# A hybrid decoder step on one core: out-projection with tokens on the output partitions, and a last down-projection that ends token tile by token tile

**Profile.** The page is one execution under the profiler, slowest core; times in us unless marked ns, Lnnn a source line. Parts: engine busy times, 40 slices in busy tenths (PEclk is TensorE's granted clock), DMA queues, the critical chain, the costliest instruction groups (busy, mean ns, idle before and its releaser), DMA issues.

```text
span 2175.6 us, 33086 instructions
## 1 busy us (share of the span) xinstructions
PE 1977.8 (91%) x12942; PEld 1667.2 (77%) x12942; DVE 737.5 (34%) x992; ACT 640.1 (29%) x882; POOL 402.1 (18%) x407
## 2 busy tenths in 40 slices
PE   5988988687999996999998985899999999999995
PEld 2777776456787775777777884799999999999994
DVE  3634334452544552111113226413122231322245
ACT  5545345232333331111012222322222222222232
POOL 2212012131111211111000214130211303022100
PEclk9999999798999997999999995999999999999996
DMA  7101101693011112223221312111111111111122
GB/s 268 50 12 41 49 15 32 207 338 114 20 59 49 38 31 89 78 87 102 81 77 39 130 29 82 40 49 39 48 44 43 48 39 48 39 48 47 41 102 83
DMA packets 144650, 156.35 MB, mean 72 GB/s; under 512 B 9361, under 2 KB 120626, under 8 KB 143426
## 3 DMA queue, kind: packets, MB, share of 16 engines
q1 hardware_dynamic: 124256, 92.59, 13.8%
q0 software_dynamic: 17312, 55.89, 7.8%
q10 hardware_dynamic: 3010, 6.90, 0.8%
HBM read 139.58 MB, written 15.76 MB: 71 GB/s over the span
## 4 chain that ended last, share of the span: by engine, by line
PE 39%; issue 37%; DVE 8%; POOL 7%; POOLq 3%; ACT 3%; DMA 2%; DVEq 1%; PEld 1%; ACTq 0%; PEldq 0%; SPq 0%
PE psum L268 23%; POOL work L709 6%; PE psum L1846 6%; PE psum L1592 2%; POOLq L687 2%; DVE work L1303 2%; PE psum L1605 1%; DVE nmax L1145 1%; PE psum L1673 1%; ACT work L834 1%; DMA work<-in_cache_v 1%; DVE work L1382 1%; PE psum L1821 1%; PE psum L1667 1%; ACT work L845 1%
## 5 line engine op out<-in xcount | busy, mean ns | idle before, releaser
L268 PE MATMUL psum<-h_hi,w_hi 128*128 128x288 f32 (+1 forms) x2016 | 455.3, 335 | 33.1 <-DVEq L1429 12.6
L268 PE MATMUL psum<-h_lo,w_hi 128*128 128x288 f32 (+1 forms) x2016 | 446.9, 330 | 0.0
L268 PE MATMUL psum<-h_hi,w_lo 128*128 128x288 f32 (+1 forms) x2016 | 446.3, 330 | 0.0
L268 PEld LDWEIGHTS psum<-h_hi,w_hi 128*128 128x128 f32 x2016 | 307.0, 190 | 75.0 <-issue 38.0
L255 DVE TENSOR_TENSOR w_lo<-w_raw,w_hi 128x1024 fp32r<-128x1024 f32 x116 | 182.2, 1570 | 452.7 <-ACT w_hi L251 445.2
L268 PEld LDWEIGHTS psum<-h_lo,w_hi 128*128 128x128 f32 x2016 | 307.8, 190 | 30.4
L268 PEld LDWEIGHTS psum<-h_hi,w_lo 128*128 128x128 f32 x2016 | 306.8, 189 | 30.4
L709 POOL TENSOR_TENSOR work<-work 128x1088 f32<-128x1088 f32 x56 | 142.4, 2543 | 508.5 <-ACTq L984 508.5
L1927 PE MATMUL psum<-u_hi,w_hi 128*128 128x288 f32 (+1 forms) x768 | 168.7, 328 | 0.0
L1927 PE MATMUL psum<-u_lo,w_hi 128*128 128x288 f32 (+1 forms) x768 | 168.7, 328 | 0.0
L1927 PE MATMUL psum<-u_hi,w_lo 128*128 128x288 f32 (+1 forms) x768 | 168.7, 328 | 0.0
(11 more groups left out here) (327 smaller groups left out, 2077.4 us busy)
## 6 DMA issues: line engine op xcount, KB each, us to landing
w_raw<-in_w_in SPq DMA_DIRECT2D x44, 512.0 KB, 3.9
work<-in_cache_k SPq DMA_DIRECT2D x64, 256.0 KB, 6.1
work<-in_cache_v POOLq DMA_DIRECT2D x64, 256.0 KB, 4.4
work<-in_ada_w POOLq DMA_DIRECT2D x32, 512.0 KB, 4.1
w_raw<-in_w_mlp_up SPq DMA_DIRECT2D x32, 512.0 KB, 4.1
w_raw<-in_w_mlp_down SPq DMA_DIRECT2D x32, 512.0 KB, 3.4
work<-in_ada_w SPq DMA_DIRECT2D x8, 1024.0 KB, 15.1
out<-work POOLq DMA_DIRECT2D x12, 512.0 KB, 3.5
```

Of the source, the lines that this page charges most:

```text
L268: last = nc.tensor.matmul(out[:, a:b], w, m[:, k, a:b], start=(k == 0 and w is wh and m is h_hi), stop=(k == KD - 1 and w is wl))
```

**Old kernel.**

| | us |
|---|---|
| median of 3 runs | 2175.11 (2173.74 to 2176.85) |
| the profiled execution | 2177.14 |
| its span, first to last instruction | 2175.6 |
| TensorE busy in the span | 1977.8 (91%) |
| VectorE, ACT, POOL busy | 737.5, 640.1, 402.1 |

**Computes.**

```python
def rmsnorm(x, w):
    r = x32 * lax.rsqrt(jnp.mean(x32 * x32, axis=-1, keepdims=True) + RMS_EPS)
    return (r * w.astype(jnp.float32)).astype(x.dtype)
...
    y = (g_h * br_h + g_f * br_f) @ lw['w_out']
...
    x = x + gt1 * rmsnorm(y, lw['n1_post'])
    h = rmsnorm(x, lw['n2_pre']) * (1.0 + sc2) + sh2
    u = jnp.square(jax.nn.relu(h @ lw['w_up'])) @ lw['w_down']
    x = x + gt2 * rmsnorm(u, lw['n2_post'])
```

**Change tried.**

**Out-projection.** Its output now has tokens on partitions: the activations are the stationary operand (128 channels x 128 tokens) and the weights move, 512 columns at a time. Tokens come in nine tiles, in the order prompt tiles 0 to 4, the 64 sample tokens, prompt tiles 5 to 7. In a first pass TensorE goes over the 8 channel tiles for the first four token tiles together, which fill PSUM's eight banks; then each other token tile follows by itself. All eight weight tiles are kept in places of their own, since the second pass reads them all again.

**Norms.** A token's squares are now summed along the free axis by ACT's accumulating square, straight from PSUM; POOL adds eps and raises one column to the power -1/2; VectorE scales by that per-token scalar and a row of channel weights in one instruction. The rows (weights times modulation, and the shift) are made per channel as before, transposed by TensorE in the last gate pair, stored to memory, and loaded back spread over partitions: 3 x 9 transfers on SP's queue, between the last weight loads (a fourth set of 9 for the last norm comes in the first MLP block). The eight transposes that bring a finished tile back to channels on partitions stand between the products of later tiles.

**First MLP units.** Units 0 and 1 are made in their three pieces of columns, in an order that lets each piece start when its token tiles are there. The first block now stands ahead of the loop.

**Last down-projection.** It makes tokens 0 to 511 for all 8 output tiles, then tokens 512 to 1087, VectorE adding each onto `yT` from PSUM. Transposes of the first four token tiles stand between products of the second group, and every tile is normed, added to x1 and stored by itself, 512 KB in one transfer.

The core of the diff (waits, names and layouts are left out where they say nothing more):

```diff
+        ORDER = [0, 1, 2, 3, 4, NT, 5, 6, 7]
...
+            def load_rows(v, row_p, row_s, landed):
+                sp.dma_start(row_p.rearrange("p (d x) -> p d x", x=P),
+                             rows_of[0, v].unsqueeze(0).broadcast_to([P, KD, P])).then_inc(landed, 16)
+                for b in range(NB):
+                    sp.dma_start(row_s[LS * b:LS * b + LS, :].rearrange("p (d x) -> p d x", x=P),
+                                 rows_of[1 + b, v].unsqueeze(0).broadcast_to([LS, KD, P])).then_inc(landed, 16)
+
+            for k in range(4):
+                load_out(k)
+            for e in order:
+                sp.wait_ge(done_of[e], 5)
+            for s in range(3):
+                load_x(s)
+            load_out(4)
+            sp.wait_ge(rows_stored, 16)
+            for v in range(3):
+                load_rows(v, rows_p[v], rows_s[v], rows_landed)
+                load_out(5 + v)
...
+            def rstd(cell, done):
+                nc.gpsimd.tensor_scalar(cell, cell, EPS, None, ALU.add)
+                pool.drain()
+                nc.gpsimd.tensor_tensor(cell, cell, half[0:cell.shape[0], 0:1], ALU.pow).then_inc(done, 1)
...
+            def add_shift(s):
+                r = token_rows(s)
+                pool.wait_ge(h2_scaled, s + 1)
+                nc.gpsimd.tensor_add(y_tok[s % 3][0:r, :], y_tok[s % 3][0:r, :],
+                                     (rows_p if r == P else rows_s)[2][0:r, :])
+                pool.drain().then_inc(h2_raw, 1)
...
+            def token_squares(s, src, ready, cell, done):
+                act.wait_ge(ready, s + 1)
+                ACTIVATE(sq_out[0:token_rows(s), :], src, ACT.Square, scale=1.0 / 32.0, accum_out=cell)
+                act.drain().then_inc(done, 1)
...
+            def y_normed(s):
+                r = token_rows(s)
+                dve.wait_ge(y_rstd, s + 1)
+                if s >= 3:
+                    dve.wait_ge(h_tr, NT + s - 2)
+                v.scalar_tensor_tensor(y_tok[s % 3][0:r, :], psum[0:r, y_out(s):y_out(s) + 1024], stat[0:r, s:s + 1],
+                                       rows_for(s)[0][0:r, :], ALU.mult, ALU.mult).then_inc(acc_read, 1)
...
+            dve.wait_ge(rows_landed, 16 * 3 * (NB + 1))
+            for s in range(3):
+                y_normed(s)
+                add_x(s)
...
+            def finish_tile(t):
+                r = P if t < NT else TS
+                dve.wait_ge(y_rstd, NT + 1 + t + 1)
...
+                v.scalar_tensor_tensor(f_tok[t % 3][0:r, :], psum[0:r, fin_at(t):fin_at(t) + 1024], stat[0:r, t:t + 1],
+                                       (post2_p if t < NT else post2_s)[0:r, :], ALU.mult, ALU.mult)
+                dve.drain().then_inc(fin_scaled, 1)
...
+                if t not in POOL_ADDS:
+                    v.tensor_add(x1_rows[t], x1_rows[t], f_tok[t % 3][0:r, :])
+                    dve.drain().then_inc(fin_ready, 1)
...
+            def out_step(s, k):
+
+                tok = slice(P * ORDER[s], P * ORDER[s] + token_rows(s))
+                for m, weights in ((h_hi, (out_hi[k], out_lo[k])), (h_lo, (out_hi[k],))):
+                    for w in weights:
+                        for a in (0, 512):
+                            last = mm(psum[0:token_rows(s), y_out(s) + a:y_out(s) + a + 512], m[:, k, tok], w[:, a:a + 512],
...
+            for k in range(KD):
+                pe.wait_ge(merged_split, k + 1)
+                pe.wait_ge(w_lo_ready, U_OUT + k + 1)
+                pe.wait_ge(w_hi_ready, U_OUT + k + 1)
+                for s in range(4):
+                    last = out_step(s, k)
...
+            half_way = {5: 1, 6: 3, 7: 5, 8: 6}
+            at_end = {4: 0, 5: 2, 6: 4}
+            for s in range(4, NT + 1):
+                pe.wait_ge(acc_read, U_OUT + (s - 3 if s < 6 else s - 1))
+                for k in range(KD):
+                    last = out_step(s, k)
...
+                    if k == 3 and s in half_way:
+                        h2_transposed(half_way[s])
+                if s in at_end:
+                    h2_transposed(at_end[s])
...
+            splits_ready(U_MLP)
+            pe.wait_ge(acc_read, U_OUT + 8)
+            pe.wait_ge(h_split, KD + 7)
+            up_piece(0, 0)
+            h2_transposed(7)
+            splits_ready(U_MLP + 1)
+            pe.wait_ge(acc_read, U_OUT + 9)
+            up_piece(1, 0)
+            pe.wait_ge(h_split, KD + 8)
+            up_piece(0, 1)
+            h2_transposed(8)
+            up_piece(1, 1)
...
+            for d in range(KD):
+                if d % 2 == 0:
+                    splits_ready(LAST + UT + d // 2)
+                if d >= 3:
+                    pe.wait_ge(fin_sum, d - 2)
+                last_down(d, first_out(d), [(0, 512, 0)], first=(d == 0)).then_inc(down_half, 1)
+            pe.wait_ge(acc_read, 3 * UT * (NMB - 1) + (ACC_MLP + UT))
+            for d in range(KD):
+                if d:
+                    pe.wait_ge(fin_sum, KD + max(d - 1, 0))
+                last_down(d, second_out(d), [(0, SIDE, 512), (SIDE, 2 * SIDE, 512 + SIDE)]).then_inc(down_half, 1)
+                if d % 2 == 0:
+                    if d == 0:
+                        pe.wait_ge(fin_sum, KD)
+                    finish_transposed(d // 2)
+            pe.wait_ge(fin_sum, 2 * KD)
+            for t in range(4, NT + 1):
+                finish_transposed(t)
```

More of the change, by code:

```diff
@@ L472, in _ @@
+            for i in range(3):
+                sp.wait_ge(x_stored[i], 16 * 2 * (NT + 1) // 3)
         @block.gpsimd
@@ L969, in mlp_block @@
+            high_part(8)
+            phase_end(act, "act", 6)
+            def mlp_block(it, first=False, last=False):
                 for j in range(UT):
-                    hi(U_MLP, 2 * UT, it, j + 1)
+                    if not (first and j == 0):
+                        hi(U_MLP, 2 * UT, it, j + 1)
                     n, slot, _ = number(U_MLP, 2 * UT, it, j)
@@ L975, in mlp_block @@
                     ACTIVATE(u_hi[:, j, :], relu[j % 2], ACT.Square).then_inc(u_hi_ready, 1)
+                    if first and j == 1:
+                        act.wait_ge(rows_tr, 2)
+                        ACTIVATE(post2_T, bank(7, 0, P, rows=KD * NC), ACT.Copy)
+                        act.drain()
+                        act.dma_start(rows_dram[:, 3, :], post2_T).then_inc(rows_stored, 16)
+                if last:
+                    return
                 for j in range(UT):
-                    if not (last and j == UT - 1):
-                        hi(U_MLP, 2 * UT, it, UT + j + 1)
+                    hi(U_MLP, 2 * UT, it, UT + j + 1)
                     n, slot, _ = number(U_MLP, 2 * UT, it, UT + j)
@@ L1359, in _ @@
                         .then_inc(mod_added, 1)
+            with dve.Fori(0, KD // 2 - 1) as it:
+                merge_pair(it)
+            merge_pair(KD // 2 - 1, last=True)
             for d in range(KD):
@@ L1417, in _ @@
[L1417 to L1429 removed]
+            dve.drain().then_inc(rows_calc, 1)
@@ L1430, in _, with mlp_block @@
+            lo(U_MLP, 0, 0, 1)
+            y_normed(8)
+            add_x(8)
+            low_part(7)
+            x1_normed(8)
+            r = token_rows(8)
+            v.tensor_add(y_tok[2][0:r, :], y_tok[2][0:r, :], rows_for(8)[2][0:r, :])
+            dve.drain().then_inc(h2_raw, 1)
+            low_part(8)
             phase_end(dve, "dve", 6)
-            def mlp_block(it, last=False):
+            def mlp_block(it, first=False, last=False):
                 for j in range(UT):
-                    lo(U_MLP, 2 * UT, it, j + 1)
+                    if not (first and j == 0):
+                        lo(U_MLP, 2 * UT, it, j + 1)
@@ L1480, in _ @@
+            for t in range(3, NT + 1):
+                finish_tile(t)
         @block.tensor
@@ new lines, in up_piece @@
+            def up_piece(j, i):
+                a, b = PIECES[i]
+                slot = (U_MLP + j) % 2
+                for k in range(KD):
+                    wh, wl = (w[:, slot, P * k:P * k + P] for w in (w_hi, w_lo))
+                    for w, m in ((wh, h_hi), (wh, h_lo), (wl, h_hi)):
+                        last = mm(acc(slot)[:, a:b], w, m[:, k, a:b], start=(k == 0 and w is wh and m is h_hi),
+                                  stop=(k == KD - 1 and w is wl))
+                return last
@@ new lines, in _, with last_down @@
+            down_units(0)
+            with pe.Fori(1, NMB - 1) as it:
+                up_units(it)
+                down_units(it)
+            up_units(NMB - 1)
+            def last_down(d, out, pieces, first=False):
+                for k in range(UT):
+                    if first:
+                        u_ready(NMB - 1, k)
+                    at = 2 * P * k + P * (d % 2)
+                    wh, wl = (w[d // 2][:, at:at + P] for w in (down_hi, down_lo))
+                    for w, m in ((wh, u_hi), (wh, u_lo), (wl, u_hi)):
+                        for a, b, c in pieces:
```

(3 more changed lines are left out.)

598 lines of the change are left out of this document (334 added, 264 removed).

**After the run.** The kernel now needs 3.4% less time.

The changed kernel takes 2101.23 us in the median (2096.52 to 2110.52, 4 runs) beside 2175.98 for the kernel before: ratio 0.9655, 95% interval 0.9613 to 0.9697. It is faster, as forecast, and inside the range; it is 13 us above the forecast 2088, and the profiled execution (2101.83, span 2100.3) is 11.7 above the 2090 that was worked out for it. Where those 11.7 us are is the subject of what follows.

A forecast was written before the change was run, and what follows sets the result against it. Two stretches around the norms, 118.6 us with TensorE partly idle at a low clock, were the target; elsewhere TensorE is full. Saving 60 + 27 = 87 us from 2177.14 gives 2090 profiled, 2088 median; range 2080 to 2110.

The forecast's parts named there:

- Part 1: Out-projection to third MLP unit: that unit starts at 1325.8 instead of 1386.0, 60 us saved.
- unseen price of the small steps: POOL's one-column steps in the norms, in no row: 0.5 us for the power, 0.25 for add and drain.
- the rival of dear steps: POOL's small steps cost 1.82 us, TensorE waits 11 to 16 us, the end grows 3 to 4: 2102 to 2108; chance 0.12.
- The new wait of 2.1 ahead of the third unit: Third MLP unit needs unit 0's weight slot; TensorE waits 2.1 us for the splits.
- The slow start: Out-projection's first products run slow after TensorE's wait, adding 1.3 us.
- covered with 0.6 us to spare: Out-projection: a tile's chain to finished rows, 11.7 us, hides behind TensorE's 12.3 for the next tile.
- The rival that was to make the kernel slower than before: Row loads go one at a time, delaying VectorE's first scaling: 2132, or 2197 at twice the load time; chance 0.06.
- the end goes tile by tile without overlap: Rival at the kernel's end: five tiles of 6.4 us take 32 us instead of 16.6: 2103; chance 0.08.
- Part 2: Start of the last down-projection to the end: 73.7 us instead of 100.5, 27 us saved.
- x1 comes back in one load of 14.7 us, issued some 4 us in, first asked for at 36: hidden: Last down-projection: x1's return load costs no time.
- the "2.2" for the first wait: Start of the last down-projection: products wait 2.2 us for the last low part of u.
- 16.6 + 0.9 + 2.6: Behind the last products: 16.6 us for the remaining chain, 0.9 for last issues, 2.6 for landing.

The follow-up runs named there:

- the three edits: Changed kernel with x1's load later, the first token group's k reordered and MLP unit 0 ended earlier: 2089.95 us, then 2090.66 beside 2097.3 for the changed kernel.
- the order of k: Changed kernel with the first three k of d = 0 and d = 1 run before the fourth k of both: 2105.53 us, ratio 0.967.

**Why the prediction was right, and where it was off.**

**Part 1 held to the microsecond, in part by luck.** The unseen price of the small steps was right: the power's own row is

```profile
L769 POOL TENSOR_TENSOR stat<-stat,half x27: 562/569/1542, 1236.5 to 2092.5; 128x1 f32<-128x1 f32 x24, 64x1 f32<-64x1 f32 x3
```

0.57 us where I took 0.5, between the bounds 0.19 and 1.82. That removes the rival of dear steps, whose 11 to 16 us for 1.3 more a step were of the right kind: 1.8 more a step cost 25.9. The products run mostly 0.233 us from start to start, some 30 of the first ones 0.227 (0.235 taken). The Trainium skill ("TensorE: Matmul & The Clock Gate", "Wait — 56ns, not 53.3ns?") has 215.7 ns for 512 columns warm and 426.7 cold; the traces agree with the second (0.427), and not with the first: 0.227 is the least that a stretch of products shows. The new wait of 2.1 ahead of the third unit is there to the tenth.

Other terms of part 1 were off and made up for one another. The slow start was taken from the trace of before, 1.3 us, and cost 2.7: 0.59 us for the first product and 0.427 for each of the next dozen. The first 8 us of the out-projection, before and after (granted clock 0.82 and 0.63; the products differ in size):

```profile
1187.48:1195.48 8.00, 8.00 (x40) 7.21 (x41) 8.00 (x7) 5.54 (x6) 0.00 (x0) 0.82 0.01 2
```

```profile
1191.34:1199.34 8.00, 8.00 (x23) 6.36 (x24) 8.00 (x7) 5.63 (x6) 0.00 (x0) 0.63 0.00 0
```

The full clock came 2.9 us behind the start before and 5.9 after (3.8 to 6.2 in the eleven profiles); why is open. Tile 0's transposes waited 0.9 us where no wait was forecast ("covered with 0.6 us to spare"), and the 48 sets took 24.4 us, not 23.7. Against that, a group of transposes took 0.8 to 0.9 us and not 1.0, nine times, and the products 1.0 us less in all. The 60 us are also a saving against one execution of before; against the second it is 57.1. And no run undoes a part of part 1 by itself, so how its saving is shared between the out-projection, the norms and the order of the first MLP units is argued and not shown.

**The row loads were in time.** SP issued them in three groups, of which the second took longest:

```profile
1208.16 5.76 SPq L513 DMA_DIRECT2D work<-rows_scratch  x8
...
1214.84 5.03 SPq L513 DMA_DIRECT2D work<-rows_scratch  x8
1219.91 0.36 SPq L449 DMA_DIRECT2D w_raw<-in_w_out  x1
...
1237.17 1.28 DVE L1538 SCALAR_TENSOR_TENSOR work<-psum,stat,work 128x1024 f32<-128x1024 f32 x1 [9.28 <-POOL stat L769]
```

The last group was issued by 1219.9 and VectorE's first scaling began at 1237.17, released by GpSimd's power, not by a load. The rival that was to make the kernel slower than before had no room. What eight partitions outermost cost a load is not settled by it: no row gives the landing of one. That the end goes tile by tile without overlap did not happen either.

**Part 2 is where the forecast failed: 4.9 of the 11.7 us.** The step is "x1 comes back in one load of 14.7 us, issued some 4 us in, first asked for at 36: hidden". x1 itself was in time. But I asked only when x1 is wanted, and not what its load does to the one beside it nor what stands behind that one: the fourth weight tile landed 11.6 us behind its issue instead of 3.3, VectorE waited for it in order, and a bank stayed full (2.4 us; shown twice, by moving the load and by moving the split). The second step is the "2.2" for the first wait, which was 2.1 from start to start (1.9 in its row), but was followed by 1.5 us of half clock. Products ended at 57.6 us instead of 53.6, which is these two. With both waits gone (the three edits) they end at 51.3, about the forecast's 53.6 less its 2.2. The chain behind them took 21.0 us and not 16.6 + 0.9 + 2.6 = 20.1.

**The half clock behind a wait was left out of the sum.** I had priced it at the out-projection's start alone, where the trace of before showed it, and not behind the two waits that the change brings. In the profiled execution it cost 1.5 us at each; of the six profiles that have both waits, two have it behind both and four behind one of them. The other 1.0 of the MLP's 2.5 us is mostly the blocks' own pace, 95.15 us instead of 95.04, seven times.

**The rest, 3.9 us, is no step of the working.** It lies ahead of the out-projection, where the start moves by 11 us between executions; whether the change has a part in it is not shown. A sum made against one profiled execution carries that execution's draw, the start of the stage and the MLP's pace, and 2101.23 against 2097.3 for the same program at another time is of this kind. The 4.4 us that the prediction took for the least difference a measurement tells were too few for a single execution: those of the kernel before ran from 2168.3 to 2192.3.

**What to carry to other kernels.**

Ask of a moved transfer not only when its data are wanted, but which transfers it runs beside and what stands in program order behind the engine that waits for those: a load of 11.6 us cost 2.4 us only because a sum was queued behind its split. Price a new gap of TensorE as the gap plus, at worst, the half clock that may follow. A sum that comes out right can hide terms that are wrong both ways; compare it term by term. And judge an edit by the stages of a profile when executions of one program differ by more than it is worth; an edit that loses alone (the order of k) may be right behind another.

**What was not expected of the hardware.**

A small GpSimd step is 0.22 us by itself but 0.9 to 1.3 when it begins beside a VectorE operation with both inputs from on-chip memory other than PSUM; beside one that reads a product from PSUM it stays 0.22 (at 1237.33, during the scaling shown above). In the order of time, GpSimd's add of eps at the end's first tile and at its second, and what VectorE did then:

```profile
2056.01 0.22 POOL L767 TENSOR_SCALAR stat<-stat 128x1 f32<-128x1 f32 x1 [77.64 <-ACTq L1147]
...
2063.15 1.28 POOL L767 TENSOR_SCALAR stat<-stat 128x1 f32<-128x1 f32 x1 [6.19 <-ACTq L1147]
...
2063.12 1.23 DVE L1640 TENSOR_TENSOR x_home<-x_home,work 128x1024 f32<-128x1024 f32 x1
```

The long one ends 0.1 us behind VectorE's addition, as if it had waited for it. The power has the same spread (0.57, up to 1.54 in its row above). At the end of the kernel this meets the add of eps of five of the nine tiles. No run tried to part the two.

That the loop's up products run at 230 ns in one execution and at 240 in another of the same program, with the clock at 1.00 in both, was not expected either, nor that the same 2.1 us gap is followed by half clock in one execution and not in the next.
